# A read-back's second half is issued after the last down weights in a two-layer decoder trunk

**Profile.** How to read it: one execution, slowest core, us unless ns; L and a number is a source line. 1 busy time by engine, 2 the same in 40 slices (tenths; PEclk the granted TensorE clock), 3 DMA queues, 4 the chain that set the end, 5 groups by cost and what they waited for, 6 DMA issues and landing times.

```text
span 785.6 us, 12379 instructions
## 1 busy us (share of the span) xinstructions
PE 753.3 (96%) x5328; PEld 423.6 (54%) x5328; DVE 220.3 (28%) x529; ACT 200.6 (26%) x388; POOL 21.4 (3%) x30
## 2 busy tenths in 40 slices
PE   7999999989999999999799999999899999999996
PEld 6855865874444434443278466668644344434431
DVE  3157735032110101010330865531511010101003
ACT  4144357240110110011233342761401100100010
POOL 0001000000000000000000010000000000000010
PEclk9999999999999999999999999999999999999998
DMA  9937242966999999999896262257599999999994
GB/s 372 400 149 254 85 174 98 388 270 254 420 419 420 422 421 418 419 421 419 342 429 286 108 217 109 108 213 322 215 373 419 421 421 421 421 417 419 420 417 162
DMA packets 34555, 253.07 MB, mean 322 GB/s; under 512 B 3285, under 2 KB 3413, under 8 KB 8144
## 3 DMA queue, kind: packets, MB, share of 16 engines
q1 hardware_dynamic: 29824, 239.21, 74.3%
q0 software_dynamic: 4256, 12.04, 4.1%
q10 hardware_dynamic: 432, 1.19, 0.4%
HBM read 247.74 MB, written 12.58 MB: 331 GB/s over the span
## 4 chain that ended last, share of the span: by engine, by line
PE 77%; DMA 14%; DVE 4%; ACT 3%; issue 1%; SPq 0%; DVEq 0%
PE banks L943 21%; DMA ring<-in_w_exp_down_dram 12%; PE banks L972 12%; PE banks L580 12%; PE banks L572 9%; PE banks L710 7%; PE banks L895 7%; PE banks L630 2%; DMA ring<-in_mixer_weights_dram 1%; PE banks L989 1%; ACT att_buf L1168 1%; PE banks L731 1%; PE banks L953 1%; PE banks L690 1%; PE banks L652 1%
## 5 line engine op out<-in xcount | busy, mean ns | idle before, releaser
L972 PE MATMUL banks<-ring,work 128*64 128x512 f32 x512 | 116.5, 604 | 9.4 <-DMA ring<-in_w_exp_down_dram 8.5
L580 PE MATMUL banks<-ring,work 128*128 128x512 f32 (+2 forms) x320 | 114.2, 513 | 0.1
L943 PE MATMUL banks<-ring,work 128*64 128x512 f32 x512 | 111.6, 594 | 0.9 <-issue 0.9
L580 PEld LDWEIGHTS banks<-ring,work 128*128 128x128 f32 x320 | 60.0, 190 | 46.6 <-issue 42.1
L943 PE MATMUL banks<-att_buf,work 128*64 128x512 f32 x384 | 84.2, 594 | 0.0
L972 PEld LDWEIGHTS banks<-ring,work 128*64 128x64 f32 x512 | 35.1, 138 | 77.7 <-issue 62.2
L943 PEld LDWEIGHTS banks<-ring,work 128*64 128x64 f32 x512 | 36.3, 137 | 70.2 <-issue 69.5
L895 PEld LDWEIGHTS banks<-work,n_buf 128*128 128x128 f32 x512 | 60.7, 192 | 25.0 <-issue 22.7
L572 PE MATMUL banks<-work,ring 128*128 128x256 f32 x320 | 71.4, 380 | 2.1 <-DMA ring<-in_mixer_weights_dram 1.7
L895 PE MATMUL banks<-work,n_buf 128*128 128x128 f32 x512 | 68.9, 283 | 2.1 <-DVE work L1502 2.1
L1608 DVE TENSOR_TENSOR work<-work,banks 128x512 f32<-128x512 f32 x16 | 11.0, 687 | 199.0 <-PE banks L943 199.0
(11 more groups left out here) (219 smaller groups left out, 607.8 us busy)
## 6 DMA issues: line engine op xcount, KB each, us to landing
ring<-in_w_exp_down_dram SPq DMA_DIRECT2D x30, 2048.0 KB, 16.0
ring<-in_mixer_weights_dram SPq DMA_DIRECT2D x16, 2048.0 KB, 13.6
ring<-in_w_exp_up_dram SPq DMA_DIRECT2D x16, 2048.0 KB, 17.4
att_buf<-in_w_exp_gate_dram SPq DMA_DIRECT2D x16, 2048.0 KB, 18.0
ring<-in_w_exp_gate_dram SPq DMA_DIRECT2D x16, 2048.0 KB, 14.6
att_buf<-in_w_exp_up_dram SPq DMA_DIRECT2D x8, 2048.0 KB, 19.0
work<-in_w_exp_up_dram SPq DMA_DIRECT2D x8, 2048.0 KB, 22.1
y_rows<-in_consts_dram POOLq DMA_DIRECT2D x8, 512.0 KB, 6.1
```

Source lines behind the costliest of these rows:

```text
L580: last = mm(banks[:, bank, i * n:(i + 1) * n], h_t[:, c, t * P:(t + 1) * P], w[:, c, f0:f0 + n], start=c == 0, stop=c == KC - 1)
L943: last = mm(banks[r0:r0 + SLOTS, bank, :], xg[:, row, r0:r0 + SLOTS], w[:, e, c, :], start=j % 2 == 0 and c == 0, stop=j % 2 == 1 and c == ...
L972: last = mm(banks[r0:r0 + SLOTS, 5 + nh, :], hid_t[:, row, r0:r0 + SLOTS], w[:, e, c, nh * 512:(nh + 1) * 512], start=row == 0, stop=row = ...
```

**Timings so far.**

| | us |
|---|---|
| time, median of 3 runs | 785.94 (784.94 to 789.98) |
| the profiled execution's own time | 787.37 |
| its span | 785.6 |
| TensorE matmul busy | 753.3 (96%) |
| VectorE busy | 220.3 (28%) |
| ScalarE busy | 200.6 (26%) |
| GpSimd busy | 21.4 (3%) |
| DMA, mean over the span | 322 GB/s |

**Task.**

```python
for l in range(DEPTH):
    h = rms_norm(x, attn_norm_g[l])
    proj = h @ w_in[l]
    ...
    x = x + mix @ w_out[l]
    h2 = rms_norm(x, ffn_norm_g[l])
    x = x + hierarchical_moe(h2, ...)

# hierarchical_moe, after routing has made comb (tokens x experts, two entries a row)
for e in range(MOE_N_EXPERTS):
    he = jax.nn.silu(t @ w_g[e]) * (t @ w_u[e])
    y = y + comb[:, e:e + 1] * (he @ w_d[e])
```

**Patch.** GpSimd waits for the landing of the last half chunk of down weights (`s_row3`) before it issues the read-back of the second tile. The first tile's read-back stays where it was.

```diff
                 for t in range(NT):
                     src = y_rows[:, :].rearrange("(k t p) d -> p t k d", k=2, t=NT)[:, t]
+                    if t == 1:
+                        pool.wait_ge(s_row3, 16 * (l + 1))
                     pool.dma_start(y_back[:, t], src).then_inc(s_yin[t], 16)
```

**Effect.** New time over old: 1.0109, so slower.

| | before | changed |
|---|---|---|
| time, median of 6 runs, us | 788.24 (784.94 to 790.41) | 795.09 (794.45 to 798.02) |
| the profiled execution, us | 787.37 | 794.58 |
| its span, us | 785.6 | 792.7 |
| mean granted clock of TensorE | 0.996 | 0.986 |
| TensorE matmul busy, us | 753.3 | 756.4 |

The ratio is 1.0109, with a 95% interval from 1.0086 to 1.0132: the kernel got slower by about 8.6 us (6.8 to 10.4, the ratio's ends on 788.24). The two medians of the table are 6.9 us apart and the two profiles 7.1, both near the lower end of that interval. The time is above the predicted range.

What follows compares the result with a forecast made beforehand. Transfers were taken to set the pace at each layer's end. From 785.9 us, layer 0 adds 3.3 and layer 1 0.5, giving 789.7 us, within 786.3 and 793.5 eight times in ten.

Steps and rivals of the forecast that it cites:

- Weights 2.5 us earlier: End of each layer: without 1 MB beside them, the last down weights land near 384.9 (layer 0) and 770.5 (layer 1).
- The second half of the read-back, alone, at 390.9: End of layer 0: issued once the weights land, it takes 5.7 us plus some 0.3 us, landing at 390.9.
- First final add of layer 0 at 393.4: VectorE does both second-half adds first, so the final adds start at 393.4 instead of 390.62, 2.8 us later.
- The adds behind it: Layer ends after the first final add: 3.3 us later in layer 0; +0.5 in layer 1, including the four adds bunching up.
- The held mixer load: Start of layer 1: SyncE's first mixer load goes out at 391.0, 3.9 us later; next layer starts 3 to 4 later.
- case of a faster landing: Lone half lands in 4.4 us: layer 0 loses 1.3, layer 1 wins 1.4, ending at 785.8; no separate chance given.
- The first final add of layer 1 where it had been: End of layer 1: VectorE is ready at 779.0, where its first final add began at 778.83; about +0.3 us.

**Why the prediction was wrong.**

**The outcome and its main cause.** The prediction was 789.7 us, within 786.3 and 793.5, from 785.9 before; the kernel took 795.09, by the ratio of 1.0109 (1.0086 to 1.0132) some 8.6 us more than before (6.9 by the medians), where 3.8 had been forecast. The main cause is where the late transfer stands in VectorE's order. The second half of the read-back lands 3.7 us later, and VectorE adds it ahead of all four final adds, which add the last pair's rows. TensorE, which brings those rows to the tokens by four scatter matmuls and needs the first final add before the third, stands idle for 5.3 us and does the last two at half clock. With the transfer just as late, but tile 0's final adds put ahead of it, the kernel took 787.6 us, 1.0007 (0.9987 to 1.0027) of the time before: nearly all of the 8.6 us is gone. By its profile that is a balance: layer 1 still starts 1.7 us later than before, since TensorE loses its clock in a wait of 4.00 us further on, and the end of layer 1 is 2.5 us shorter than before.

**Weights 2.5 us earlier: right.** One megabyte less beside them should have brought the last down weights in at 384.9 in layer 0; their matmuls began at 385.01, where they had begun at 387.38. In layer 1 they began 6.67 us after the first down matmul, for 9.29 before.

**The second half of the read-back, alone, at 390.9: right.** VectorE began its add at 390.94. The estimate of 5.7 us from issue to landing, made from a 4.4 us landing of half the size, was met to a tenth: 385.25 to 390.94. The Trainium skill, "DMA: Bandwidth & Descriptors", in "Anatomy of one DMA — SWDGE (gpsimd) path", has a fit of about 2.0 us plus bytes at 436 GB/s for such a transfer; by that page it would be an estimated 4.4 us. The trace has 5.7 us from the start of the issue to VectorE's add and 4.95 from the issue's end, so here the measurement decides.

**First final add of layer 0 at 393.4: right.** It began at 393.46, behind the late half's two adds, as forecast.

**The adds behind it: the step that failed.** The prediction let the end of the layer follow its first final add, with 3.3 us for layer 0 and, in layer 1, 0.5 us that included the four adds bunching up. It put no price on TensorE's wait. In layer 0 the last add ended 4.4 us later than before, and in layer 1 1.55 us later. The last two scatter matmuls took 1.9 us each, where they take under 1.0 at full clock. The granted clock was 0.50, that is 1.2 GHz, behind idle times of 5.29 and 5.19 us. With matmuls put into that wait the clock stayed at 1.00 there, each layer's end came about 2 us sooner, and the kernel took 791.86 us, 1.0050 (1.0027 to 1.0074) of before. The Trainium skill, "TensorE: Matmul & The Clock Gate", in "What's actually happening", says that half rate is the default and activity lifts it. These runs agree: the same two matmuls ran at 0.50 behind a wait and at 1.00 behind other matmuls.

So the clock in these two places costs 3.2 us by the medians, 4.1 by the two profiles and 4.6 by the ratios. What is left is 3.9 us (2.1 to 5.8). That it is close to the forecast 3.8 is in part luck: layer 0's end is 2.5 us later in that run, where the prediction took 3.3, and the kernel before loses its clock at the end of layer 1 and so hides part of the lateness. At full clock on both sides it is nearer 4.9 us, as far as one run can tell: the one with these matmuls and a mean granted clock of 1.0 took 789.06 us, and the three such runs of the kernel before took 783.8 to 784.3.

For layer 1 alone this step missed by most. The prediction took 0.5 us; with the change in layer 1 alone the kernel took 790.67 us, 1.0038 (1.0016 to 1.0059) of before, which is 3.0 us (1.3 to 4.6).

**A microsecond in the middle of layer 1: not the change's doing, as far as the runs tell.** In the profile of the change the clock fell once more there, and four records took 3.32 us for 1.98. But in the run with only the mixer load held back, the same four records took 3.02 us in layer 0, at 123.9 us, long before anything in which that kernel differs from the one before. The wait for VectorE ahead of them, 1.7 us, is there in every run. So this stretch loses the clock in some executions and not in others, also where nothing was changed, and this 1 us of the 7.1 between the two profiles is not counted as the change's. Whether the change makes it likelier stays open.

**The held mixer load: wrong as a cause, of little weight in the sum.** The prediction counted the next layer's first weight load, which SyncE holds until the late half has landed and which so goes out 3.7 us later, among the reasons for a late layer 1. It took 3.3 us for both together, where the late final adds alone gave 2.8. For the case of a faster landing it let the same load hide in slack. Held back by 4.3 us in the kernel before, with nothing else changed, the time was 787.0 us, 0.9994 (0.9971 to 1.0018) of before, and the first projection started 0.6 us later. The load has the slack that the normalisation and the transposes give it, nearly 4 us, and in the changed kernel the first projection was released by ScalarE, not by this load.

**The first final add of layer 1 where it had been: right, in part by luck.** The prediction had VectorE reach it only behind the late half's adds, about as late as before, and so it was: 778.76, in the time of the profile before, for 778.83. What it missed is why it had stood at 778.83. There TensorE had lost its clock waiting for the weights: from 773.04 to 776.72 for eight records that take 1.94 us at full clock. In the run with only the mixer load held back, which is the kernel before in this stretch, the clock fell for less long, and the same add began 14.0 us after the first down matmul, for 15.1 in the profile before and 15.0 with the change. So the change looks harmless to this add only against a slow execution of the kernel before.

**The case of a faster landing: a slip in the sum.** The prediction's strongest way to no change had the lone half land in 4.4 us, and left out the 0.3 us for the wait and the start that its main case has. With them layer 0 would lose 1.5 us and layer 1 win 1.1, which ends at 786.3 and not at 785.8. The landing took 5.7 us, so nothing hangs on it.

**What to carry to other kernels.**

A transfer that is taken out of a race must be followed to everything that stands behind it in the consumer's program order. Here 1 MB moved behind the weights made them land 2.5 us sooner, and the kernel still lost 8.6 us, since the late data stood first in VectorE's order; with VectorE's adds reordered the time was that of before (1.0007). And when a change lengthens a wait of TensorE, as here to 5.2 and 5.3 us, price the matmuls behind it at half clock as well: their time here doubled.

**What the runs showed that was not expected.**

- Six matmuls put into a wait of 5.3 us, useless in themselves, made the changed kernel 0.4% (by the medians) to 0.6% (by the ratios) faster.
- The kernel before pays for the clock too, and not the same in every run: at the end of layer 1, the same stretch took 18.77 us in one profile and 17.54 us in another, both with a granted clock of 0.50 in part of it.
- A stretch in the middle of a layer loses the clock in some executions behind a wait of only 1.7 us: four records took 3.02 us in one layer of a run and 1.98 us in the other.
- A wait of 2.98 us for the last weights was followed by a granted clock of 0.50 at the end of layer 1, while one of 2.80 us at the end of layer 0 of the same execution, and one of 2.98 us at the same place in another run, were followed by 1.00.
- The first mixer load of a layer can go out 4.3 us later for 0.6 us of later start.
